# A two-layer MoE trunk: round count loaded late, first picks from the ranks, the embedding split around the expert loops

## The edit

The loops start with a count of one, and each engine loads the real count in the last body. VectorE turns the ranks into the first picks at once, ahead of the gates and the count, and later makes each batch's picks during the batch before. The fullest expert's total has its own wait. The embedding's first half stays between routing and ranking, its second half goes behind the first expert of the last body. Its weights get a place in the working memory in place of a ring block (a load into `w_proj` behind the last dense block's split); the ring slot that this frees is prefetched with the others, and the half of the last down block that was parked in that working memory is loaded whole in the loop.

```diff
@@ -63,7 +63,7 @@
 BODY_BLOCKS = 3 * BODY_E
 BODIES = EXPERTS // BODY_E
 BATCHES = BODY_E // BATCH_E
-BLOCKS_A, BLOCKS_B, BLOCKS_C = 11, 11, 2
+BLOCKS_A, BLOCKS_B, BLOCKS_C = 10, 10, 2
 
 A_ORDER = ((0, "f"), (0, "q"), (0, "v"), (1, "f"), (0, "og"), (1, "q"), (1, "v"), (1, "og"))
 IN_COLUMNS = {"q": 0, "f": 1, "v": 2, "og": 3}
@@ -72,8 +72,7 @@
 SPLIT_STAGES = (0, 2, 3, 5)
 SET_STAGE = (0, 2, 3, 3, 5)
 STAGE_SETS = {0: (0,), 2: (1,), 3: (2, 3), 5: (4,)}
-PREFETCH = (5, 0, 1, 2, 7, 3)
-PROJ = 10
+PREFETCH = (4, 5, 0, 1, 2, 7, 3)
 DENSE_RING = RING - 2
 W_LO_SLOT, BENCH_SLOT = RING - 2, RING - 1
...
@@ -214,15 +213,15 @@
         g_max, g_sum, g_w, top1, top2, top_d, top_x, top_s, w_1, w_2 = (
             pair(3440 + 2 * n, 1) for n in range(10))
         g_dif, g_exp, g_eq, g_cum, g_hot, g_pen = (pair(3464 + 8 * n, GROUPS) for n in range(6))
-        e_log, e_dif, e_eq, e_cum, hot1, hot2, chosen = (
-            pair(3520 + 64 * n, EXPERTS) for n in range(7))
-        most = view(3968, 1)
-        over = view(3976, 7)
-        n_over = view(3984, 1)
-
-        p_tok = view(4096, 512).rearrange("p (t m) -> p t m", t=NT)
-        pT = view(4608, 512).rearrange("p (k s) -> p k s", k=NT)
-        parked_down = view(4096, SLOT // 2)
+        e_log, hot1, hot2, chosen = (pair(3520 + 64 * n, EXPERTS) for n in range(4))
+        e_eq, e_cum = (pair(1792 + 64 * n, EXPERTS) for n in range(2))
+        most = view(3776, 1)
+        over = view(3784, 7)
+        n_over = view(3792, 1)
+
+        p_tok = view(3200, 512).rearrange("p (t m) -> p t m", t=NT)
+        pT = view(3800, 512).rearrange("p (k s) -> p k s", k=NT)
+        w_proj = view(4400, 2048).rearrange("p (k n) -> p k n", k=NT)
         sig = view(5120, 1024).rearrange("p (t n) -> p t n", t=NT)
 
...
@@ -422,14 +416,6 @@
         def _(sp):
             def load(key, src):
                 sp.dma_start(slot_of(key, src), src).then_inc(landed[place[key][0]], 16)
-
-            def last_down(layer):
-                return moe_w_down[layer][EXPERTS - 1].rearrange("(p c) n -> p c n", c=D_EXPERT // P)
-
-            def load_half_parked(layer):
-                sp.wait_ge(proj_ps, 4 * layer + 4)
-                sp.dma_start(parked_down.rearrange("p (c n) -> p c n", n=D),
-                             last_down(layer)[:, 0:2]).then_inc(parked_in[layer], 16)
 
             def load_expert(layer, i, k):
 
@@ -489,14 +475,14 @@
                             else:
                                 sp.wait_ge(added, 3)
                             load_under_activations(layer, 0)
-                    sp.wait_ge(piece_used, (PIECES - 1) * dense.index((phase, PROJ - 1)) + PIECES // 2)
+                    sp.wait_ge(piece_used, (PIECES - 1) * dense.index((phase, len(blocks) - 1)) + PIECES // 2)
+                    if layer == 0:
+                        sp.wait_ge(o_ready, 4)
+                    sp.dma_start(w_proj, over_rows(ple_w_proj[layer])).then_inc(proj_in[layer], 16)
                     load_under_weights(layer, 0)
                     sp.wait_ge(added, 2 * layer + 2)
                     load_under_weights(layer, 1)
                     load_under_activations(layer, 1)
-                    wait_used(sp, phase, PROJ)
-                    load_expert(layer, 0, PROJ % DENSE_RING)
-                    load_half_parked(layer)
                     with sp.Fori(0, BODIES - 1) as i:
                         it = r * BODIES + i
                         for k in range(BODY_BLOCKS):
@@ -506,11 +492,7 @@
                         if k + RING in PARKED:
                             continue
                         wait_read(layer, r * EXPERTS + (EXPERTS - BODY_E), k)
-                        if k + RING == BODY_BLOCKS - 1:
-                            sp.dma_start(ring[:, RING - 1, SLOT // 2:].rearrange("p (c n) -> p c n", n=D),
-                                         last_down(layer)[:, 2:4]).then_inc(moe_landed[layer][RING - 1], 16)
-                        else:
-                            load_expert(layer, BODIES - 1, k + RING)
+                        load_expert(layer, BODIES - 1, k + RING)
                     sp.wait_ge(rounds_ready[layer], 1)
                     sp.reg_load(rounds, rounds_i[0:1, layer:layer + 1])
...
@@ -783,10 +765,28 @@
             load_p(0)
             high(act, ("a", 9), range(PIECES))
 
-            def projected(layer, j, t):
-
-                act.wait_ge(proj_ps, 4 * layer + 2 * j + t + 1)
-                act.activation(xs[:, t, BANK * j:BANK * j + BANK], pb[:, 2 + t, :], ACT.Copy).then_inc(pp_ready, 1)
+            def projected(layer, j, t, r=0):
+
+                half = slice(BANK * j, BANK * j + BANK)
+                act.wait_ge(proj_ps[layer], r * NT + (NT * j + t + 1))
+                act.activation(xs[:, t, half], pb[:, 2 - 2 * j + t, :], ACT.Copy).then_inc(pp_ready[layer], 1)
+
+            def expert_batch(layer, r, i, b, between=None):
+                it = r * BODIES + i
+                act.wait_ge(pgt_ps[layer], it * BATCHES + (b + 1))
+                act.activation(pick_gT, pb[:, 3, 256:512], ACT.Copy).then_inc(pgt_ready[layer], 1)
+                for e in range(BATCH_E * b, BATCH_E * b + BATCH_E):
+                    act.wait_ge(h_ps[layer], it * BODY_E + (e + 1))
+                    act.activation(silu, pb[:, 2, 0:P], ACT.Silu).then_inc(silu_done[layer], 1)
+
+                    at = SLOTS * (e % BATCH_E)
+                    act.wait_ge(y_ps[layer], it * BODY_E + (e + 1))
+                    for g, done in ((0, moe_freed), (1, y_act)):
+                        act.activation(y_sb[at:at + SLOTS, 256 * g:256 * g + 256],
+                                       pb[SLOTS * g:SLOTS * g + SLOTS, 3, 0:256],
+                                       ACT.Copy).then_inc(done[layer], 1)
+                    if between and e == 0:
+                        between()
 
             def moe(layer):
...
-                act.wait_ge(dif_ready[layer], 1)
+                act.wait_ge(dif_ready, 2 * layer + 1)
                 for t in range(NT):
                     act.activation(g_exp[:, t], g_dif[:, t], ACT.Exp,
-                                   accum_out=g_sum[:, t]).then_inc(rexp_done[layer], 1)
+                                   accum_out=g_sum[:, t]).then_inc(rexp_done, 1)
                 projected(layer, 0, 0)
-                act.wait_ge(dif_ready[layer], 2)
-                act.activation(top_x, top_d, ACT.Exp).then_inc(rexp_done[layer], 1)
+                act.wait_ge(dif_ready, 2 * layer + 2)
+                act.activation(top_x, top_d, ACT.Exp).then_inc(rexp_done, 1)
                 projected(layer, 0, 1)
-                projected(layer, 1, 0)
-                projected(layer, 1, 1)
-                act.wait_ge(rounds_ready[layer], 1)
-                rounds = act.value_load(rounds_i[0:1, layer:layer + 1], min_val=1, max_val=8)
+                rounds = act.alloc_register(f"act_rounds{layer}")
+                act.reg_mov(rounds, 1)
                 with act.Fori(0, rounds) as r:
-                    with act.Fori(0, BODIES) as i:
-                        it = r * BODIES + i
+                    with act.Fori(0, BODIES - 1) as i:
                         for b in range(BATCHES):
-                            act.wait_ge(pgt_ps[layer], it * BATCHES + (b + 1))
-                            act.activation(pick_gT, pb[:, 3, 256:512], ACT.Copy).then_inc(pgt_ready[layer], 1)
-                            for e in range(BATCH_E * b, BATCH_E * b + BATCH_E):
-                                act.wait_ge(h_ps[layer], it * BODY_E + (e + 1))
-                                act.activation(silu, pb[:, 2, 0:P], ACT.Silu).then_inc(silu_done[layer], 1)
-
-                                at = SLOTS * (e % BATCH_E)
-                                act.wait_ge(y_ps[layer], it * BODY_E + (e + 1))
-                                for g, done in ((0, moe_freed), (1, y_act)):
-                                    act.activation(y_sb[at:at + SLOTS, 256 * g:256 * g + 256],
-                                                   pb[SLOTS * g:SLOTS * g + SLOTS, 3, 0:256],
-                                                   ACT.Copy).then_inc(done[layer], 1)
+                            expert_batch(layer, r, i, b)
+                    act.wait_ge(rounds_ready[layer], 1)
+                    all_rounds = act.value_load(rounds_i[0:1, layer:layer + 1], min_val=1, max_val=8)
+                    act.reg_mov(rounds, all_rounds)
+
+                    def second_half():
+                        for t in range(NT):
+                            projected(layer, 1, t, r)
+
+                    expert_batch(layer, r, BODIES - 1, 0, second_half)
+                    for b in range(1, BATCHES):
+                        expert_batch(layer, r, BODIES - 1, b)
                 high(act, ("bc"[layer], 0), FIRST)
-                act.wait_ge(scat_done[layer], rounds * (BODIES * BATCHES))
+                act.wait_ge(scat_done[layer], all_rounds * (BODIES * BATCHES))
```

(228 more changed lines are left out.)

7 lines of the change are left out of this document (1 added, 6 removed).

## What the kernel has to compute

```python
D_MODEL, SEQ, N_GROUPS, EXPERTS_PER_GROUP, N_EXPERTS, TOP_K, D_EXPERT, D_PLE = 1024, 256, 4, 8, 32, 2, 512, 256

def hier_moe(h, w_group, b_group, w_expert, b_expert, w_gate, w_up, w_down):
    ...
    grp_prob = jax.nn.softmax((t @ w_group).astype(f32) + b_group.astype(f32), axis=-1)
    grp_w, grp_idx = lax.top_k(grp_prob, 1)
    ...
    top_logit, top_i = lax.top_k(e_logits, TOP_K)
    gate = grp_w * jax.nn.softmax(top_logit, axis=-1)
    expert = grp_idx * EXPERTS_PER_GROUP + top_i
    ...
        hid = jax.nn.silu(xb @ w_gate[e]) * (xb @ w_up[e])
        return hid @ w_down[e]
    ...

def reference(x, p, ...):
    ...
    for i in range(DEPTH):
        ...
        x = x + mix
        x = x + hier_moe(rmsnorm(x, norm_ffn[i]), moe_w_group[i], moe_b_group[i], moe_w_expert[i],
                         moe_b_expert[i], moe_w_gate[i], moe_w_up[i], moe_w_down[i])
        x = x + (p[i] @ ple_w_proj[i]) * jax.nn.sigmoid(rmsnorm(x, norm_ple[i]) @ ple_w_gate[i])
    return rmsnorm(x, final_norm)
```

## Baseline

| | before |
|---|---|
| median of 3 runs | 1291.78 us |
| profiled execution, its own time | 1289.67 us |
| its span | 1288.0 us |
| granted clock, mean | 0.887 of full speed |
| busy: TensorE, VectorE, ScalarE | 69%, 29%, 26% of the span |
| HBM read | 455.19 MB, 354 GB/s over the span |
| longest chain by engine | PE 45%, DMA 40%, DVE 6%, ACT 6% |

### Its profile

One profiled execution on the slowest core, in us unless ns is written; L12 is line 12 of the kernel. 1 busy time (PEld: TensorE's weight loads), 2 busy tenths in 40 slices (PEclk: granted clock), 3 DMA queues, 4 the chain that ended last, 5 costly groups with the idle time before them and its releaser, 6 DMA issues.

```text
span 1288.0 us, 20773 instructions
## 1 busy us (share of the span) xinstructions
PE 888.2 (69%) x8789; PEld 600.4 (47%) x8789; DVE 378.5 (29%) x899; ACT 335.8 (26%) x702; POOL 12.7 (1%) x29
## 2 busy tenths in 40 slices
PE   7998986375566656575899879756655656464676
PEld 6887854242333333343679657433423334232345
DVE  6756431010112111011674464211211111110126
ACT  6664330010001001100675654200100110010027
POOL 1000000000000000000000000000000000000000
PEclk9999999797889788887999889987988878888899
DMA  9843879999999999999974236999999999999981
GB/s 347 295 173 132 344 298 428 428 424 428 428 424 426 429 426 427 428 426 382 370 238 148 99 132 269 365 428 427 426 427 427 427 428 428 427 428 427 426 313 50
DMA packets 59875, 457.51 MB, mean 355 GB/s; under 512 B 9464, under 2 KB 12048, under 8 KB 34704
## 3 DMA queue, kind: packets, MB, share of 16 engines
q1 hardware_dynamic: 57024, 453.37, 85.6%
q10 hardware_dynamic: 2768, 2.88, 0.8%
HBM read 455.19 MB, written 1.05 MB: 354 GB/s over the span
## 4 chain that ended last, share of the span: by engine, by line
PE 45%; DMA 40%; DVE 6%; ACT 6%; issue 3%; SPq 0%; DVEq 0%; ACTq 0%
DMA ring<-in_moe_w_up_dram 40%; PE pb L1695 12%; PE pb L1424 7%; PE pb L1710 5%; PE pb L1444 4%; PE pb L1665 4%; PE acc L1719 4%; PE acc L1474 3%; ACT w_hi L399 1%; DVE work L1199 1%; DVE work L1204 1%; ACT work L818 1%; PE pb L1619 1%; PE acc L1362 1%; PE pb L1766 1%
## 5 line engine op out<-in xcount | busy, mean ns | idle before, releaser
L1695 PE MATMUL pb<-ring,work 128*32 128x256 f32 x3968 | 295.5, 462 | 246.0 <-DMA ring<-in_moe_w_up_dram 245.3
L1695 PEld LDWEIGHTS pb<-ring,work 128*32 128x32 f32 x3968 | 161.4, 132 | 374.2 <-issue 331.7
L1199 DVE TENSOR_TENSOR work<-work,pb 128x128 f32<-128x128 f32 x64 | 23.8, 371 | 517.8 <-ACT work L818 517.8
L1710 PE MATMUL pb<-ring,work 128*32 128x256 f32 x2016 | 122.0, 382 | 74.6 <-DVE work L1204 71.9
L818 ACT ACTIVATE work<-pb 128x128 f32<-128x128 f32 x64 | 17.8, 278 | 493.3 <-PE pb L1695 493.3
L408 DVE TENSOR_TENSOR w_lo<-ring,w_hi 128x512 fp32r<-128x512 f32 x176 | 114.8, 691 | 60.8 <-ACT w_hi L399 60.6
L399 ACT ACTIVATE w_hi<-ring 128x512 fp32r<-128x512 f32 x176 | 104.6, 633 | 84.2 <-PE pb L1424 36.2
L1710 PEld LDWEIGHTS pb<-ring,work 128*32 128x32 f32 x2016 | 63.3, 109 | 133.0 <-DVE work L1204 74.9
L823 ACT ACTIVATE work<-pb 32x256 f32<-32x256 f32 x128 | 47.8, 373 | 184.6 <-PE pb L1710 183.0
L1208 DVE COPY work<-pb 32x256 f32<-32x256 f32 x128 | 54.3, 424 | 136.0 <-PE pb L1710 135.1
L1719 PE MATMUL acc<-work 128*128 128x512 f32 x128 | 58.7, 602 | 17.3 <-DVE work L1208 17.3
(11 more groups left out here) (245 smaller groups left out, 952.2 us busy)
## 6 DMA issues: line engine op xcount, KB each, us to landing
ring<-in_moe_w_down_dram SPq DMA_DIRECT2D x62, 2048.0 KB, 28.2
ring<-in_moe_w_up_dram SPq DMA_DIRECT2D x62, 2048.0 KB, 34.3
ring<-in_moe_w_gate_dram SPq DMA_DIRECT2D x60, 2048.0 KB, 32.8
ring<-in_a_w_in_dram SPq DMA_DIRECT2D x7, 2048.0 KB, 17.2
ring<-in_ple_w_gate_dram SPq DMA_DIRECT2D x4, 2048.0 KB, 15.7
ring<-in_w_kv_dram SPq DMA_DIRECT2D x4, 2048.0 KB, 21.6
ring<-in_a_w_o_dram SPq DMA_DIRECT2D x2, 2048.0 KB, 19.9
parked<-in_moe_w_gate_dram SPq DMA_DIRECT2D x4, 1024.0 KB, 11.6
```

Of the source, the lines that this page charges most:

```text
L1199: dve.tensor_tensor(hid.rearrange("p (c a) -> p a c", c=COLS), silu.rearrange("p (a c) -> p a c", c=COLS), pb[:, 2, P:2 * P].rearrange("p ...
L1695: last = pe.matmul(pb[SLOTS * g:SLOTS * g + SLOTS, 2, 0:256], xg[:, c, at:at + SLOTS], both[:, :, cut:cut + P], start=c == 0, stop=c == NC ...
L1710: last = pe.matmul(pb[SLOTS * g:SLOTS * g + SLOTS, 3, 0:256], hidT[:, SLOTS * c:SLOTS * c + SLOTS], down[c][:, 256 * g:256 * g + 256], sta ...
```

## A guess before measuring

The prediction took weight transfers to bound the expert loops. A 5.6 us earlier start less 1.8 us charged at the loops' ends gave a net gain of 3.8 us, some 0.3%: 1288 us, range 1281 to 1293.

## Measured

New time over old: 0.993, so faster.

| | before | after |
|---|---|---|
| median of 6 runs | 1292.03 us (1287.86 to 1294.26) | 1281.93 us (1278.68 to 1283.77) |
| profiled execution, its own time | 1289.67 us | 1283.77 us |
| its span | 1288.0 us | 1282.0 us |
| granted clock, mean | 0.887 | 0.885 |

The change makes the kernel faster: the ratio of the times is 0.993, 95% interval 0.9913 to 0.9947, some 9 to 10 us. The profiled execution after is the slowest of its six, so the two traces differ by 6.0 us only.

What follows compares the result with a forecast made beforehand.

Steps and rivals of the forecast that it cites:

- the likeliest case (within 0.5%): Whole kernel: time after the change stays within 0.5% of before, chance 0.66.
- the earlier start: Start of both expert loops: the weight stream begins 2.8 us earlier in each layer, 5.6 us together.
- the cost at the loops' end: Loop ends: last down block grows to 2 MB, delaying gate weights; charged 1.3 us in layer 1, 0.5 in layer 0.
- The loop bounded by transfers, an earlier start is kept: Expert loops: transfers at about 428 GB/s bound them; an earlier stream start is kept, a few microseconds of engine work are not.
- The gather 3.1 us earlier because the picks follow the ranks: Ahead of layer 0's loop: picks no longer wait for gates, count and register load; gather near 167.4, 3.1 us earlier.
- the embedding's second half only where it lands: Last body of the loop: the moved half lands where TensorE waits for transfers, so it was priced at nothing.
- 2.8 us earlier in each layer: First freed ring slots: the first expert frees them, so the stream starts 2.8 us earlier per layer, after gates and count.
- come out of the saturated stream: Counter-case, both layers: the extra 1 MB costs 4.9 us of stream, gate weights late 3.6 us; about 1295 us, no own chance.

## Looking back

### Why the prediction was right or wrong

**The main cause.** Time in this kernel is set by when the expert loops' weight transfers get on, and with the change they get on about 8 us earlier in the two layers together, for two reasons: the first gather of a loop no longer waits for late picks and the embedding's second half, and 3 MB of loads no longer stand ahead of the loop's own. As a mark serves the start of the sixth expert of the last body, which waits for its weights in every trace. Counted from the first matmul that ranks the layer's tokens (the rank matmul), it starts 8.05 us earlier, and the time fell from 1292.03 to 1281.93 us (ratio 0.993). In four variants of the new kernel the mark and the time move together. With the first picks made late again, the mark is 0.57 us earlier than before the change and the ratio is 0.9992 (1.0 us); with the embedding's second half back in front of the gather, 3.61 us and 0.9973 (3.5 us); with both, 2.27 us and 0.9975 (3.2 us); with 3 MB loaded ahead of the loop again, 7.75 us and 0.9941 (7.6 us). The 8.05 us are two things of about equal size. The first load into a ring slot that an expert has freed (the first freed load) is issued 4.38 us earlier (3.09 in layer 0, 1.29 in layer 1). And the stretch from that load to the mark is 3.67 us shorter.

**The number.** 1288 us was predicted, with a range of 1281 to 1293, and 1281.93 was measured. It lies in the range, at its lower edge, and the likeliest case (within 0.5%) was the wrong one: it is 0.7 to 0.8% faster, which had a chance of 0.25. The sum forecast a gain of 3.8 us and 9 to 10 came, so the range held by its width and not by its terms: the earlier start came out smaller than forecast (4.38 us for 5.6), the cost at the loops' end was charged too high (1.8 us for 0.7), and a shorter stretch behind the start (3.67 us) had no term.

**The loop bounded by transfers, an earlier start is kept: right.** The loops run at 424 to 430 GB/s before and after, and every variant's time follows its transfers.

**The gather 3.1 us earlier because the picks follow the ranks: right in size, incomplete in its reason.** The gather moved from 4.86 to 1.70 us behind the rank matmul in layer 0, 3.16 us. But the prediction named only VectorE's order (gates, count and register load) as what held it. It priced the embedding's second half only where it lands, at nothing, and gave no term to its leaving the old place. That step failed. With the picks early and the embedding's 3.68 us back in front, the gather came 4.66 us after the rank matmul although its picks were there 3 us before, and the kernel took 1286.37 us; with the embedding moved and the picks late it took 1289.82 us; with both back, 1287.74. Before the change, picks and embedding ended together (170.47 and 170.48 us): either alone would have moved the gather by little. That the landing place costs nothing fits the traces, as the mark behind it still waits some 10 us for weights; leaving the old place was what counted.

**2.8 us earlier in each layer: half right.** The first freed load came 3.09 us earlier in layer 0, but only 1.29 in layer 1. There TensorE was idle for 3.01 us ahead of the rank matmul, and the gather took 5.47 us at a granted clock of 0.69 of full speed over that stretch, so between its two levels of 1.2 and 2.4 GHz; with the old order, where the embedding fills the wait, it took 3.79 at a granted clock of 1.00. The Trainium skill says in "TensorE: Matmul & The Clock Gate", section "What's actually happening", that the clock rests at the low level and that recent activity releases it. The trace agrees: the slow ones among the loops' first gathers (5.26 to 5.47 us) follow 3.01 to 3.85 us of idle time, the fast ones (3.73 to 3.84 us) follow the embedding or a shorter wait. The loss in layer 1 isn't there in every trace of this order of work: with 3 MB loaded ahead of the loop again and nothing else changed, TensorE waited 1.32 us there, the gather took 3.84 us, and the first freed load came 2.86 us earlier than before.

**The missing term: the 3 MB ahead of the stream.** The prediction charged the start by the time of issue alone. Before, the loads of the first freed slots were issued from 178.40 while 3 MB were still being moved (DMA share 1.07 from 175 to 180 us; the last of the 3 MB landed at 181.9); after, they met idle transfers. The first freed load landed 10.1 and 9.9 us after its issue before (layers 0 and 1), and 7.9 and 7.8 us after the change; in the six loops of the variants without the 3 MB it took 7.9 to 8.2 us, but for one of 9.4. The Trainium skill says in "DMA: Bandwidth & Descriptors", section "Queues, rings and completion order", that each DMA engine consumes descriptors in ring order; the later landing of the loads behind the 3 MB agrees with that. With 3 MB put back the first freed load landed 10.0 us after its issue in both layers, the stretch behind it grew by 1.88 us for both layers, and the kernel took 1282.99 us. So about 1.9 of the 3.67 us are shown to be this. The other 1.8 us were not isolated. 1.6 of them are in layer 1, where the stretch was 409.71 us before, 408.11 with the 3 MB put back and 407.0 to 407.1 in the four other kernels, and they do not arise at the start: up to the sixth expert of layer 1's first body the kernel before and the one with the 3 MB agree (54.24 and 54.10 us behind the first freed load; 53.0 to 53.1 in the four others), and by the third expert of the second body the kernel before is 1.62 us behind (124.24 and 122.62). Between the two, in the trace of before alone, TensorE stands still for 2.67 us ahead of the second body's gather, with nothing in the profile that it waits for, and this gather takes 5.46 us in place of 3.73. Whether that pause is what cost the 1.6 us, and whether it belongs to the old code or to this one trace, is open.

**The cost at the loop's end: right in kind, too large.** The last down block, which the loop now loads whole (2 MB), was feared to cost 1.8 us by way of the gate weights behind it. The split of those weights did wait for them (1.31 us in layer 0, 0.94 in layer 1), but the transposes that follow came only 0.54 and 0.17 us later, 0.7 in all. That this block would also come out of the saturated stream did not happen: in layer 0 it is issued at 597.58 us, when the sixth expert of the last body is already done, and runs beside the last two experts.

**What the two traces leave.** Before, the seventh expert of layer 0's last body waited 2.27 us for its weights and ran 5.35 us; after, 0.47 and 3.66. That is 3.2 us more for the change in this pair of traces, but the four variants have 3.66 there too, so it belongs to this one trace of before or to the old transfers; that is open. The other way, the mixers took 4.5 us longer in the trace after. The first rank matmul came between 164.83 and 168.38 us in the kernels with the change (the earliest and the latest share the mixer's program and its loads), so most of this is scatter. With the 8.05 us at the mark and the 0.7 us at the loops' end this adds up to the 6.0 us between the two traces; that the medians differ by 10.1 us is not broken down further.

### What to carry to other kernels

When a wait is to be shortened, look at all that ends together with it: of two delays that end within 0.1 us of each other both must go, and taking away either alone moves the work behind them by little (here the gather stayed at 4.66 to 5.15 us behind the rank matmul in layer 0, and came at 1.70 with both gone). In a stretch bound by transfers, ask when the first byte of the stream can move: not only when it is issued, but also what is queued ahead of it (here 3 MB, which cost about 1 us a layer). An engine freed of filler work may wait, and the work behind the wait may run slower: with the embedding moved away and the picks late, TensorE stood still for 3.85 us and the gather took 5.26 us, and 3.84 us with the embedding back in front.

### What the runs showed of the hardware that was not expected

Where a filler ran faster, the work behind it ran slower. In layer 1 the embedding's first half took 5.3 to 5.4 us, at a granted clock of 0.68, in three traces (before the change, with the embedding's second half back in front, and with 3 MB loaded ahead of the loop again). The wait ahead of the rank matmul was then 1.31 to 1.32 us, and TensorE kept its clock: with the 3 MB the gather took 3.84 us at 1.00. Where the same matmuls ran at a granted clock of 1.00 and took 3.68 us, the wait was 3.01 or 3.02 us, and what came behind the ranks ran slowly: the gather in 5.47 us at 0.69 after the change, or the embedding's second half in 5.18 at 0.70 with picks late and embedding in front. No run changed the filler's clock by itself, so that the one causes the other is not shown.

The lines of the kernel with both pieces back in front, layer 1:

```profile
800.11 0.41 PE L1642 MATMUL pb<-work,before 128*128 128x32 f32 x2 [3.02 <-DVE work L1145]
...
801.44 5.18 PE L1672 MATMUL pb<-work 128*128 128x512 f32 x8
```

The length of a wait alone does not decide. At the start of the second and third bodies of layer 0, TensorE stands still for 2.6 to 3.2 us ahead of the gather in all six traces. In three of them (among them before the change, after waits of 3.03 and 3.10 us) both gathers then took 3.83 us; in the three others (among them after the change, after 2.62 and 2.58 us) both took 5.46 us.
